# First group of own rows turned by TensorE, ahead of the second halo group's norm

## The diff under test

The own rows of group 0 are no longer turned by DMA and modulated by VectorE in place. TensorE turns them in four rounds of eight transposes, two column blocks to a round, all through PSUM bank 7; ScalarE and VectorE each take one block out of the bank and modulate it on the way. The delay before their norm falls from 20.0 to 15.5 us and the settling time from 16.0 to 10.0 us in the plan, so that their sums of squares stand ahead of those of halo group 1. Only the six cores with halo groups have the change. Core of the diff:

```diff
+        self.on_pe = not x and (run, tg) == ("o1", 0)
@@ norm, head
                 P.put("row", N, i)
-                P.turns(N, i, 2 if n.folded else 1)
+                if not n.on_pe:
+                    P.turns(N, i, 2 if n.folded else 1)
@@ norm, rest
+            if n.on_pe:
+                for f in range(4):
+                    P.put("trf", N, f, us=8 * 0.056)
+                    P.put("trmoda", N, 2 * f)
+                    P.put("trmodv", N, 2 * f + 1)
+                    if f < 3:
+                        yield 3.0
+                return
             for c in range(KC):
                 P.put("hmod", N, c)
@@ own_rows
-        o1[tg] = norm("n1", delay, ("o1", tg), settle=16.0)
+        o1[tg] = norm("n1", delay, ("o1", tg), settle=10.0 if G.norms["o1", tg].on_pe else 16.0)
@@ post, mid
-                own_rows(3 if G.x else tg, 20.0)
+                own_rows(3 if G.x else tg, 15.5 if tg == 0 and not G.x else 20.0)
@@ tensor, row_ready
-                if u.run:
+                if u.run and not norms[N].on_pe:
                     pe.wait_ge(S["hmod"], at["hmod", N, k])
                 elif k % 2:
                     pe.wait_ge(S["trmodv"], at["trmodv", N, k])
@@ tensor, trf
+                    if norms[N].on_pe:
+                        bank = 7
+                        if f == 0:
+                            pe.wait_ge(S["row"], at["row", N, 3])
+                            pe.wait_ge(S["mcol"], at["mod", 4, 3])
+                        else:
+                            pe.wait_ge(S["trmoda"], at["trmoda", N, 2 * f - 2])
+                            pe.wait_ge(S["trmodv"], at["trmodv", N, 2 * f - 1])
...
-                            t = pe.transpose(out=psb[4 + f][:, (4 * (c % 2) + i) * 128:(4 * (c % 2) + i + 1) * 128],
+                            t = pe.transpose(out=psb[bank][:, (4 * (c % 2) + i) * 128:(4 * (c % 2) + i + 1) * 128],
                                              in_=xn_of(N, i)[:, c * 128:(c + 1) * 128], identity=ident[:])
@@ tensor, mod
+                        if (j, c4) == (5, 0) and not G.x:
+                            pe.wait_ge(S["trmoda"], at["trmoda", ("o1", 0), 6])
+                            pe.wait_ge(S["trmodv"], at["trmodv", ("o1", 0), 7])
@@ scalar, sumsq: the buffer of the scaled rows comes free
+                    elif before is not None and norms[before].on_pe:
+                        act.wait_ge(S["trf"], at["trf", before, 3])
@@ scalar, trmoda (vector, trmodv likewise)
                         act.wait_ge(S["trf"], at["trf", N, c // 2])
-                        src = psb[4 + c // 2]
+                        src = psb[7 if norms[N].on_pe else 4 + c // 2]
-                    act.activation(out=h1_rows(N[1])[:, c, :], in_=src[:, 0:512], func=AF.Identity,
+                    act.activation(out=(h_of(N) if norms[N].on_pe else h1_rows(N[1]))[:, c, :], in_=src[:, 0:512], func=AF.Identity,
                                    scale=cols[:, c:c + 1], bias=cols[:, 8 + c:9 + c]).then_inc(S["trmoda"], 1)
```

More of the change, by code:

```diff
@@ L52, in __init__ @@
             u.hb = ix % 2 + (2 if not x and u.run == 0 and u.q == 0 and u.tg >= 2 else 0)
-        self.norms = {(run, tg): Norm(run, tg) for run in ("h1", "h2", "o1", "o2", "f")
+        self.norms = {(run, tg): Norm(x, run, tg) for run in ("h1", "h2", "o1", "o2", "f")
                       for tg in (self.first_tgs if run == "h1" else range(self.h_tgs) if run == "h2" else
@@ L159, with __init__ @@
 class Norm:
-    def __init__(self, run, tg):
+    def __init__(self, x, run, tg):
         self.run, self.tg = run, tg
@@ L1054, in last_turn @@
         def last_turn(run, i):
-            return max(at["turn", N, i] for N in norms if N[0] == run and i < norms[N].nt)
+            return max(at["turn", N, i] for N in norms if N[0] == run and i < norms[N].nt and not norms[N].on_pe)
         def o_rows(tb):
@@ L1101, in tensor @@
                     N, f = key
[L1102 to L1105, removed]
+                    if norms[N].on_pe:
[6 more added lines that the diff above has]
+                            pe.wait_ge(S["trmodv"], at["trmodv", N, 2 * f - 1])
+                    else:
+                        bank = 4 + f
+                        if f == 0:
+                            pe.wait_ge(S["row"], at["row", N, 2])
+                            pe.wait_ge(S["rowa"], at["rowa", N, 3])
+                    if norms[N].on_pe:
+                        pass
+                    elif N[1] == 1 and f >= 2:
                         pe.wait_ge(S["mcol"], at["mod", f - 2, 3])
@@ L1445, in scalar @@
                     N, c = key
-                    if N[1] == 0:
+                    if N == ("h1", 0):
                         act.wait_ge(S["tr0"], 4)
@@ L1577, in vector @@
                         dve.wait_ge(S["trf"], at["trf", N, c // 2])
-                        src = psb[4 + c // 2]
+                        src = psb[7 if norms[N].on_pe else 4 + c // 2]
                     dve.wait_ge(S["trmoda"], at["trmoda", N, c - 1])
-                    ts(out=h1_rows(N[1])[:, c, :], in0=src[:, 512:1024], scalar1=cols[:, c:c + 1],
+                    ts(out=(h_of(N) if norms[N].on_pe else h1_rows(N[1]))[:, c, :], in0=src[:, 512:1024], scalar1=cols[:, c:c + 1],
                        scalar2=cols[:, 8 + c:9 + c], op0=ALU.mult, op1=ALU.add).then_inc(S["trmodv"], 1)
```

## The computation

```
h = modulate(rms_norm(x, norm_ffn1), sh1, sc1)          # h * (1 + sc1) + sh1
x = x + 0.5 * gt1 * swiglu(h, ffn1_w_gate, ffn1_w_up, ffn1_w_down)
h = modulate(rms_norm(x, norm_mix), sh2, sc2)
x = x + gt2 * hybrid_mixer(h, w_in, ...)                # each row looks back over up to 2048 rows
h = modulate(rms_norm(x, norm_ffn2), sh3, sc3)
x = x + 0.5 * gt3 * swiglu(h, ffn2_w_gate, ffn2_w_up, ffn2_w_down)
```

## The kernel as it stood

| | before |
|---|---|
| time, median of 3 runs | 2241.93 us (2241.0 to 2243.52) |
| span of the profiled execution, slowest core (core 3) | 2236.9 us |
| spans of the other cores with halo groups (1, 2, 5, 6, 7) | 2224.3 to 2233.6 us |
| spans of cores 0 and 4 | 2202.1 and 2197.9 us |
| mean granted clock of TensorE, core 3 | 0.992 |
| TensorE matmul busy | 2145.4 us (96%) |
| VectorE, ScalarE, GpSimd busy | 1041.5, 588.7, 497.4 us |
| chain of work that ended last | TensorE 87%, DMA 4%, VectorE 2%, GpSimd 2%, ScalarE 1% |

### Its profile

The page is one execution under the profiler, slowest core; times in us unless marked ns, Lnnn a source line. Parts: engine busy times, 40 slices in busy tenths (PEclk is TensorE's granted clock), DMA queues, the critical chain, the costliest instruction groups (busy, mean ns, idle before and its releaser), DMA issues.

```text
span 2236.9 us, 34137 instructions; the slowest of 8 cores (2197.9 to 2236.9 us)
## 1 busy us (share of the span) xinstructions
PE 2145.4 (96%) x11340; PEld 1032.7 (46%) x11340; DVE 1041.5 (47%) x1849; ACT 588.7 (26%) x1039; POOL 497.4 (22%) x607
## 2 busy tenths in 40 slices
PE   1899999999999999999999999899999999999999
PEld 1344444444444444444555555444444544444444
DVE  1254444436644454454545454666433444454443
ACT  2511111123311101136777775211121211111110
POOL 2211210014311122034635645310001212010100
PEclk9999999999999999999999999999999999999999
DMA  9843651208653466087442545741311445052302
GB/s 145 182 60 45 91 80 20 38 14 223 146 76 46 59 95 132 1 185 105 58 51 35 61 48 76 114 51 15 76 38 19 116 69 73 4 74 39 57 36 106
DMA packets 251681, 165.54 MB, mean 74 GB/s; under 512 B 168432, under 2 KB 232048, under 8 KB 249584
## 3 DMA queue, kind: packets, MB, share of 16 engines
q0 software_dynamic: 146832, 127.95, 36.0%
q1 hardware_dynamic: 104672, 35.31, 8.0%
HBM read 207.93 MB, written 19.92 MB: 102 GB/s over the span
## 4 chain that ended last, share of the span: by engine, by line
PE 87%; DMA 4%; issue 2%; DVE 2%; POOL 2%; ACT 1%; SPq 1%; another core or an unknown queue 0%; POOLq 0%; ACTq 0%; DVEq 0%
PE ps L1070 87%; DMA Dw<-ffn_w_gate 2%; DMA B<-B 2%; SPq L2077 1%; ACT C L1438 1%; POOL C L2005 1%; DVE B L1589 0%; DMA C<-C 0%; POOL rstd L2000 0%; SPq L2075 0%; PE ps L1112 0%; DMA B<-C 0%; DVE A L1600 0%; DVE C L1772 0%; ACT Dw L1479 0%
## 5 line engine op out<-in xcount | busy, mean ns | idle before, releaser
L1070 PE MATMUL ps<-B,Dw 128*128 128x512 bf16 (+2 forms) x6144 | 1319.2, 371 | 17.4 <-DMA Dw<-ffn_w_gate 5.6
L1070 PEld LDWEIGHTS ps<-B,Dw 128*128 128x128 bf16 x6144 | 596.5, 98 | 665.7 <-issue 43.3
L1070 PE MATMUL ps<-Dw,E 128*128 128x512 bf16 x1960 | 445.3, 381 | 9.8 <-DVE E L1595 6.3
L1460 ACT ACTIVATE E<-ps 128x512 f32<-128x512 f32 (+1 forms) x264 | 152.7, 578 | 1145.9 <-PE ps L1070 1139.1
L1595 DVE TENSOR_TENSOR E<-ps,E 128x512 bf16<-128x512 f32 (+1 forms) x256 | 171.1, 668 | 601.2 <-PE ps L1070 585.8
L1600 DVE TENSOR_TENSOR A<-ps,A 128x512 f32<-128x512 f32 x552 | 372.7, 689 | 80.7 <-PE ps L1070 79.1
L1070 PEld LDWEIGHTS ps<-Dw,E 128*128 128x128 bf16 x1960 | 188.7, 98 | 251.4 <-issue 36.8
L1913 POOL DMA_DIRECT2D Dw<-ffn_w_gate x60 | 42.5, 708 | 468.6 <-PE ps L1070 468.6
L1070 PE MATMUL ps<-B,C 128*128 128x512 bf16 (+1 forms) x512 | 114.1, 366 | 1.7 <-DVE Dw L1799 1.7
L1625 DVE CAST Dw<-ps 128x480 bf16<-128x480 f32 (+2 forms) x88 | 47.4, 554 | 117.0 <-PE ps L1070 117.0
L1952 POOL DMA_DIRECT2D Dw<-w_in x60 | 54.2, 912 | 161.9 <-PE ps L1070 156.9
(11 more groups left out here) (118 smaller groups left out, 1322.6 us busy)
## 6 DMA issues: line engine op xcount, KB each, us to landing
Dw<-w_in POOLq DMA_DIRECT2D x60, 256.0 KB, 6.5
Dw<-ffn_w_down POOLq DMA_DIRECT2D x58, 256.0 KB, 5.8
Dw<-ffn_w_gate POOLq DMA_DIRECT2D x48, 256.0 KB, 5.0
Dw<-ffn_w_up POOLq DMA_DIRECT2D x48, 256.0 KB, 4.9
C<-w_ada POOLq DMA_DIRECT2D x24, 512.0 KB, 7.5
out<-A SPq DMA_DIRECT2D x15, 512.0 KB, 2.6
A<-xh POOLq DMA_DIRECT2D x3, 2048.0 KB, 48.3
A<-xo POOLq DMA_DIRECT2D x3, 2048.0 KB, 9.7
```

The source lines that it names most:

```text
L1070: return pe.matmul(out, lhsT=lhsT, rhs=rhs, start=first, stop=final)
L1460: act.activation(out=sgb[b][:, 0:w], in_=pss[b][:, 0:w], func=AF.Silu).then_inc(S["silu"], 1)
```

## A guess before measuring

The prediction took TensorE as the bound on the six cores with halo groups. It weighed +2.6 us at worst (+4 - 3.2 + 1.8) against -1.4 us at best, took +1, and forecast 2243 us, range 2239 to 2247.5 us.

## Measured

Change in run time: +0.59%.

The changed kernel took 2257.26 us as the median of four runs, against 2242.44 us before (2241.0 to 2243.52). The ratio is 1.0059, with a 95% interval of 1.0043 to 1.0075: about 13 us slower, between 10 and 17. The other three runs took 2254.5 to 2258.36 us, and the profiled one of them 2256.15 us. Its slowest core is now core 2 with a span of 2254.6 us; core 3, the slowest before, went from 2236.9 to 2248.3 us.

What follows compares the result with a forecast made beforehand.

Steps and rivals of the forecast that it cites:

- The gain: Hand-over to group 0's own rows: closing five TensorE gaps, 3.2 us, less 1.8 us net for added transposes, gains 1.4 us.
- The second halo group slides into the place that the own rows had: Own norm goes first on GpSimd: halo rows from 526.0 us, modulated columns near 541 us; modulation before began at 536.60 us.
- Products of gate and up wait some 4 us longer: Behind the late halo modulation on in-order VectorE, TensorE waits too: +2.6 us at worst, -1.4 at best, +1 taken.
- also sits behind this: The last of four transpose rounds on TensorE was said to stand behind the halo group's late modulation; no size given.
- The later own groups lose 3 us more at each of two hand-overs: Delayed halo norms push later own groups' turns, 3 us per hand-over, for 2249 us; slower by over 0.2% given 0.16.

## Review

### Why the prediction was wrong

The forecast was 2243 us, between 2239 and 2247.5; the kernel took 2257.26 us. The main cause is the order. The own rows' norm (sums of squares, scaling, turning, modulation) now stands ahead of the norm of the second halo group. So that group's rows were scaled at 527.29 instead of 517.89 us on core 3. The last of their DMA transposes landed, and VectorE's modulation of them began, ten microseconds later (546.60 instead of 536.60 us), and each engine whose order came to a step that needed it stood still. The largest single loss was one wait of TensorE: the fourth round of the own rows' transposes needed VectorE's eviction of the third, that eviction stood behind the late modulation, and TensorE stopped for 10.51 us. With that halo group's DMA transposes left out, the wait was 0.4 us.

The loss lies in the hand-over from halo to own rows. From the first sum of squares of the first halo group to the 29th gate activation behind it, the mean of the six cores with halo groups was 155.6 us before and 169.3 us after, 13.7 us more. The new order alone, with the own rows still turned by DMA, cost 7.4 us of that. The change with its four rounds close together, ahead of the late modulation, cost 9.0 us. So along this path the order is 7.4 us, the turning 1.6 us and the place of the last rounds 4.7 us. Along the other path the shares differ: turning on TensorE in the old order, with one round 5.17 us behind the modulation, cost 6.4 us, and the order on top of it 7.3 us. About half is the order either way; how the rest divides is not settled.

Step by step:

- *The gain: the gaps at the first own products, 3.2 us, less 1.8 us for the transposes.* Right as far as it went, though the first of the five gaps, 0.48 us, was a wait for VectorE's product of gate and up and not for own rows. The gaps fell to 0.4 us. The four rounds held back the products behind them by 0.44, 0.44, 0.45 and 0.81 us, 2.1 us in sum.
- *The second halo group slides into the place that the own rows had; first modulated columns near 541 us.* The mechanism was right, the size was not. The forecast took the own rows' 15 us from scaling to modulation (526.03 to 541 us). The halo group's own figure in the same trace was 18.7 us (517.89 to 536.60), and after the change it was 19.3 us (527.29 to 546.60). The modulation began at 546.60 us, ten microseconds late and not four. The halo group's fourth transpose is issued 0.4 us behind a 2 MB load, that of the next own rows. It took 13.8 us to land, where the first three took 3.2 to 3.3 us and the last of the own rows' transposes, in the kernel before, 3.07 us.
- *Products of gate and up wait some 4 us longer, and the gap moves to the last halo group; at worst +2.6 us, taken as +1.* This is the step that failed. That the last round "also sits behind this" was said, and it was left out of the sum without a reason. TensorE's order puts the fourth round ahead of a gate product, so its wait stopped TensorE for 10.51 us, 9.9 to 10.5 on all six cores. With the rounds close together, ahead of the modulation, the products did wait for VectorE, 4.8 us in the mean of the six cores, as the forecast had it.
- *The later own groups lose 3 us more at each of two hand-overs, as the strongest way to a slower run.* That happened at one of the two. On core 3 TensorE waited 5.75 us for the second group of own rows (0.27 us before), and not at all for the third (2.17 us before). The trace names the fourth round as the reason: ScalarE's sums of squares of the second group wait for the buffer that this round reads, and stood 12.02 us for it, until 550.93 us. Those rows had been in place since some 543 us, as their load was issued at 532.27 us and landed 10.8 us later. With them the third halo group's scaling slid from 539.42 to 556.91 us. The forecast of 2249 us for this case lacked the gap at the fourth round.

Two ways out of the gap show that it was not the only limit. With the late modulation moved down VectorE's order, by ten microseconds of the plan's estimate, the hand-over was still 8.1 us longer than before. One reason on core 3 is that a gate activation on ScalarE then stood behind sums of squares that waited 4.38 us for the load of the next own rows; TensorE lost 3.04 us by it. With the late transposes left out altogether, in both kernels, the change was still 9.1 us longer in the mean of cores 5 to 7 (12.2 us with them), with 5.9 to 12.4 us from core to core.

VectorE did not pass over the step that waited. The third round's transposes were done by 535.9 us and ScalarE's half of that round was out at 538.9 us, so VectorE's half could have gone then; it ran at 549.13 us, behind the modulation, and VectorE was idle until 546.60 us. The Trainium skill says, on its page "DVE: scalar operands, raw-bit mode, write accounting and state across instructions", in the section "Flops that outlive an instruction": "The DVE's queue is one in-order queue". The trace agrees.

What stays open: both splits rest on one profile of each kernel, and cores of one kernel differ by 3 to 11 us. That the 2 MB load is what held up the fourth transpose is argued from its place and was not tried: no run issued that load behind the transpose, and none moved the wait of ScalarE's sums off the fourth round. Whether turning on TensorE would pay in the old order with every round ahead of the modulation or behind it was not tried either; as placed there, with the second round 5.17 us behind the modulation, the kernel took 1.0026 times the time of before (1.0004 to 1.0049).

### What to carry to other kernels

When a step is moved ahead of another, price that other step: follow its rows from the engine that now starts later to everything that stands behind its landing, on each in-order engine, and use that step's own durations rather than its neighbour's. A small piece of work on the bottleneck engine that needs another engine's eviction can turn that engine's idle time into the bottleneck's: here four rounds of 0.6 to 1.0 us brought a wait of 10.51 us. The buffer such a piece reads is held as long as it waits, which stopped ScalarE for 12.02 us as well. Gaps of 3.2 us in a hand-over of 156 us leave little to win, and a plan whose slack is unknown has much to lose.

### What the runs showed of the hardware

Of the second halo group's four DMA transposes (128 x 1024 bf16, 256 KB each), the first three landed 3.2 to 3.4 us after their issue in the change, and the fourth 13.1 to 14.7 us after its own, on all six cores. On core 3 the fourth took 13.2 us before, 13.8 us in the change and 14.1 us with the turning on TensorE in the old order. In all three, on this core, it was issued some 0.4 us behind a load of 2 MB, and a store of 1 MB was issued some 0.2 us behind it; in the change the DMA engines were 91 to 102% busy from 536 to 546 us. Taking the other four transposes that shared the time off the DMA engines, in the kernel that turned the own rows on TensorE in the old order, did not bring the landing forward (the modulation began at 537.62 against 536.60 us). The Trainium skill, on its page "DMA: Bandwidth & Descriptors", in the section "Latency and other measured facts", gives 261 GB/s for DMA transposes with a non-contiguous middle dimension. By that figure one of these would take some 1 us, as an estimate. The trace does not agree, with 3.2 us for each of the first three and 13.8 us for the fourth from issue to landing, and the measurement decides.

TensorE's granted clock fell in the long gap and stayed down for a while after it. The stretches before the gap, inside it and behind it on core 3 (span, then busy us and counts of the engines; the third figure from the end is the granted clock):

```profile
536.00:540.00 4.00, 3.32 (x16) 1.28 (x14) 0.00 (x0) 2.91 (x6) 0.00 (x0) 1.00 0.91 349
540.00:546.00 6.00, 0.00 (x0) 0.00 (x0) 0.00 (x0) 0.00 (x0) 0.00 (x0) 0.79 1.02 305
546.00:550.00 4.00, 0.18 (x3) 0.21 (x4) 3.40 (x9) 0.00 (x0) 0.00 (x0) 0.50 0.00 0
550.00:554.00 4.00, 4.00 (x17) 1.91 (x16) 0.92 (x3) 3.07 (x6) 0.00 (x0) 0.53 0.00 0
554.00:558.00 4.00, 4.00 (x21) 1.77 (x19) 0.00 (x0) 4.00 (x10) 2.31 (x3) 1.00 0.00 0
```

The first work behind the gap still ran at 0.53, near the lower of the two levels (0.50, or 1.2 GHz). The 31 products from 550.63 us took 8.38 us, where 32 products of the same size took 7.07 us at 561.54 us, with the clock at 1.00. So the gap of 10.51 us cost more than its length, here by some 1.5 us as an estimate from these two rows.
